# RWKV head sums as two single-pass products of a high and a low part, and an earlier low part in the MLP

**Profiler page.** The page is one execution under the profiler, slowest core; times in us unless marked ns, Lnnn a source line. Parts: engine busy times, 40 slices in busy tenths (PEclk is TensorE's granted clock), DMA queues, the critical chain, the costliest instruction groups (busy, mean ns, idle before and its releaser), DMA issues. The chain is left out here.

```text
span 2243.7 us, 50369 instructions
## 1 busy us (share of the span) xinstructions
PE 2165.4 (97%) x21706; PEld 2039.3 (91%) x21706; DVE 1201.1 (54%) x1716; ACT 553.0 (25%) x1026; POOL 528.0 (24%) x444
## 2 busy tenths in 40 slices
PE   8999999999999899999999999999999999999997
PEld 6899888888888798979999998899999999999997
DVE  5433643636436327353544226349396875867865
ACT  3211433424333221144211014214021121121123
POOL 0233301203022032112344420222132221222220
PEclk9999999999999999999999999999999999999999
DMA  8346512617146278136335555212122222222222
GB/s 306 140 133 133 137 48 76 133 60 176 48 122 108 35 184 252 54 128 225 135 94 93 198 94 188 94 47 72 57 85 85 89 84 85 83 85 86 85 81 80
DMA packets 111500, 252.28 MB, mean 112 GB/s; under 512 B 11936, under 2 KB 49184, under 8 KB 108448
## 3 DMA queue, kind: packets, MB, share of 16 engines
q1 hardware_dynamic: 72736, 165.66, 22.3%
q0 software_dynamic: 27840, 58.72, 13.2%
q10 hardware_dynamic: 10752, 25.35, 3.2%
HBM read 221.64 MB, written 86.77 MB: 137 GB/s over the span
## 5 line engine op out<-in xcount | busy, mean ns | idle before, releaser
L564 PE MATMUL ps<-A_s,w_split 128*128 128x364 f32 (+1 forms) x3888 | 699.5, 335 | 3.8 <-ACT zstg L2424 3.8
L564 PEld LDWEIGHTS ps<-A_s,w_split 128*128 128x128 f32 x3888 | 647.6, 189 | 31.7 <-issue 14.4
L564 PE MATMUL ps<-hid,msp 128*128 128x272 f32 (+4 forms) x2592 | 357.5, 299 | 11.2 <-DVE hid L1529 10.8
L564 PEld LDWEIGHTS ps<-hid,msp 128*128 128x128 f32 x2592 | 351.7, 189 | 16.2 <-issue 10.3
L479 POOL CAST w_split<-w_raw 128x1024 fp32r<-128x1024 f32 x78 | 88.0, 1128 | 953.6 <-issue 472.8
L556 POOL CAST msp<-mraw 128x512 fp32r<-128x512 f32 x212 | 163.7, 773 | 542.7 <-PE ps L564 530.0
L564 PE MATMUL ps<-B_s,w_split 128*128 128x364 f32 (+1 forms) x1728 | 288.2, 328 | 0.7 <-POOL w_split L481 0.7
L564 PEld LDWEIGHTS ps<-B_s,w_split 128*128 128x128 f32 x1728 | 286.7, 188 | 1.0 <-issue 1.0
L481 POOL TENSOR_TENSOR w_split<-w_raw,w_split 128x1024 fp32r<-128x1024 f32 x78 | 205.5, 2635 | 6.3
L564 PE MATMUL ps<-xb,msp 128*128 128x272 f32 x1536 | 200.2, 288 | 1.4 <-DVE F L1529 1.4
L564 PEld LDWEIGHTS ps<-xb,msp 128*128 128x128 f32 x1536 | 195.7, 188 | 1.6 <-issue 1.6
(11 more groups left out here) (260 smaller groups left out, 2561.5 us busy)
## 6 DMA issues: line engine op xcount, KB each, us to landing
w_raw<-w SPq DMA_DIRECT2D x80, 512.0 KB, 3.7
mraw<-w SPq DMA_DIRECT2D x100, 256.0 KB, 2.7
sums_up<-w POOLq DMA_DIRECT2D x24, 1024.0 KB, 9.3
mraw<-sums_up SPq DMA_DIRECT2D x64, 256.0 KB, 2.6
z<-zstg SPq DMA_DIRECT2D x83, 182.0 KB, 2.5
sums_down<-w POOLq DMA_DIRECT2D x28, 512.0 KB, 7.8
mraw<-sums_down SPq DMA_DIRECT2D x48, 256.0 KB, 3.0
F<-z SPq DMA_DIRECT2D x16, 546.0 KB, 7.3
```

Of the source, the lines that this page charges most:

```text
L564: return pe.matmul(out, lhsT, rhs, start=start, stop=stop, skip_group_check=skip)
```

**Old kernel.**

- median of 3 runs: 2244.88 us
- the profiled execution: its own time / span in the profile: 2245.65 us / 2243.7 us
- busy, share of the span: PE, PEld, DVE, ACT, POOL: 97%, 91%, 54%, 25%, 24%
- stretch 378 to 520 us (one pair): PE, DVE, ACT, POOL busy: 136.34, 68.23, 49.86, 26.77 of 142 us
- PE's waits from 1515 us on (MLP) for VectorE's `hid`: 10.8 us, 7 times, longest 2.2
- PE's waits in the whole span for the weight split (POOL): 0.7 us, once
- products with `bones`: 96 records, 259 to 808 us

**Task.**

```python
kk = kb * k_k
kk = kk / jnp.maximum(jnp.sqrt(jnp.sum(kk * kk, axis=-1, keepdims=True)), 1e-12)
kb = kb * (1.0 + (a - 1.0) * k_a)
ob, s_wkv_new = _rwkv7_scan(r, decay, kb, vb, -kk, kk * a, s_wkv)
ob = _head_norm(ob, RWKV_GN_EPS) * lnx_g + lnx_b      # subtracts the mean, divides by sqrt(var + eps)
ob = ob + jnp.sum(r * kb * r_k, axis=-1, keepdims=True) * vb
...
x = x + jnp.square(jax.nn.relu(hm @ w_up)) @ w_down
```

**Modification.** Each of the three sums now takes two tiles of type fp32r, a rounded high part (ScalarE writes it) and the remainder (VectorE subtracts), and makes two products with an fp32r copy of `bones`. The semaphore counts follow. The places of some `fill` steps, of the weight sums' issue and of one `lower` in the MLP move.

```diff
+            def head_sum(out, hi, lo, j):
+                mm(out, bones_r[:, :], hi[:, PIECES[j]], stop=False)
+                return mm(out, bones_r[:, :], lo[:, PIECES[j]], start=False)
 # finish(p), TensorE
-                fill(2)
+                fill(3)
                 for j in range(3):
-                    pe.wait_ge(csq_ready, 3 * p + j + 1)
-                    mm(sums(3, j), bones[:, :], Abuf[:, PIECES[j]]).then_inc(vr_done, 1)
-                    fill(1)
+                    pe.wait_ge(csq_ready, 6 * p + 2 * j + 2)
+                    pe.wait_ge(ctr_ready, 6 * p + j + 4)
+                    head_sum(sums(3, j), t3_r, Ab_r, j).then_inc(vr_done, 1)
+                    if j < 2:
+                        fill(1)
 # the pair, TensorE
-                    pe.wait_ge(kk_sq, 3 * p + j + 1)
+                    pe.wait_ge(kk_sq, 6 * p + 2 * j + 2)
+                    pe.wait_ge(kk_raw, 6 * p + j + 4)
                     pe.wait_ge(tanh_done, 6 * p + 2 * j + 2)
-                    mm(sums(0, j), bones[:, :], t6[:, PIECES[j]]).then_inc(kk_ss, 1)
+                    head_sum(sums(0, j), Ab_r, t6_r, j).then_inc(kk_ss, 1)
...
+        EXPS_AT, TERMS_AT = (1, 2, 4), (3, 5, 6)
                 for j in range(3):
                     if j:
-                        fill(4)
-                    pe.wait_ge(bon_prod, 3 * p + j + 1)
-                    mm(sums(3, j), bones[:, :], t5[:, PIECES[j]]).then_inc(bon_ss, 1)
-                fill(2)
+                        fill((4, 6)[j - 1])
+                    pe.wait_ge(exps_ready, 6 * p + TERMS_AT[j])
+                    pe.wait_ge(bon_prod, 6 * p + TERMS_AT[j])
+                    head_sum(sums(3, j), t3_r, t5_r, j).then_inc(bon_ss, 1)
 # the pair, VectorE
+                for j in range(3):
+                    c = PIECES[j]
+                    v.wait_ge(kk_sq, 6 * p + 2 * j + 2)
+                    tt(t6_r[:, c], t6[:, c], f32(Ab_r[:, c]), ALU.subtract).then_inc(kk_raw, 1)
...
-                for j in range(3):
-                    stream(p, j)
+                def bonus_lo(j):
+                    c = PIECES[j]
+                    v.wait_ge(exps_ready, 6 * p + TERMS_AT[j])
+                    tt(t5_r[:, c], t5[:, c], f32(t3_r[:, c]), ALU.subtract).then_inc(bon_prod, 1)
+
+                stream(p, 0)
+                stream(p, 1)
+                bonus_lo(0)
+                stream(p, 2)
+                bonus_lo(1)
+                bonus_lo(2)
...
                 for j in range(3):
+                    c = PIECES[j]
+                    v.wait_ge(csq_ready, 6 * p + 2 * j + 2)
+                    tt(Ab_r[:, c], Abuf[:, c], f32(t3_r[:, c]), ALU.subtract).then_inc(ctr_ready, 1)
 # the pair, ScalarE
                     act(t6[:, PIECES[j]], t5[:, PIECES[j]], ACT.Square).then_inc(kk_sq, 1)
+                    act(Ab_r[:, PIECES[j]], t5[:, PIECES[j]], ACT.Square).then_inc(kk_sq, 1)
...
+                    if j:
+                        bonus_hi(p, j - 1)
+                bonus_hi(p, 2)
...
                     act(Abuf[:, PIECES[j]], t1[:, PIECES[j]], ACT.Square).then_inc(csq_ready, 1)
+                    act(t3_r[:, PIECES[j]], t1[:, PIECES[j]], ACT.Square).then_inc(csq_ready, 1)
 # GpSimd, issue of the weight sums
-                for _ in range(1 if n < 21 else 2 if n < 34 else 0 if n < S_OUT - S_PW else min(1, 64 - done)):
+                for _ in range(1 if n < 34 else 0 if n < S_OUT - S_PW else 1 if n < S_CQ - S_PW + 10 else min(2, 64 - done)):
 # down_fast(i, o, d), VectorE
+                    if s == 3:
+                        v.wait_ge(m_lo, mlp_lows(i, o, d, 5))
+                        own.add(tt(tf, H22, tf, ALU.add))
+                        own.wait()
+                        lower(1, 1)
                     unit_lo(i, o, l + 4)
...
-                    if s == 3:
-                        v.wait_ge(m_lo, mlp_lows(i, o, d, 5))
-                        own.add(tt(tf, H22, tf, ALU.add))
-                    if s == 4:
-                        own.wait()
-                        lower(1, 1)
```

More of the change, by code:

```diff
@@ L198, in hybrid_step @@
         Abuf, Bbuf, t1, t5, t2, t3, t4, t6 = (F[:, k, :] for k in range(8))
+        Fr = at("Fr", [P, KT, TP], oF, F32R)
+        Ab_r, t5_r, t3_r, t6_r = (Fr[:, k, :] for k in (0, 3, 5, 7))
         NAR, TK, WU, TT, Xst, G0T, QT = [], [], [], [], [], [], []
@@ L217, in hybrid_step @@
         unit_b = at("unit_b", [P, C], oX + 4224, BF16)
+        bones_r = at("bones_r", [P, P], oX + 4352, F32R)
+        EXPS_AT, TERMS_AT = (1, 2, 4), (3, 5, 6)
         Pm, qd, ktok, vtok = ([at(f"{n}{i}", [P, RH, RC], (oE, oB + 10 * TB)[i] + 2048 * k) for i in range(2)]
@@ L1701, in carry, with f32 @@
                     tsc(Sst[:, n + 1, :], ps[:, b0 + 1 + c % 2, C * (c // 2):C * (c // 2) + C], PCs[:, n:n + 1], None, ALU.mult).then_inc(s_ready, 1)
+            def f32(x):
+                return x.bitcast(F32)
             def decays(p, j):
@@ L1720, in stream @@
                 v.wait_ge(kk_rn, 3 * p + j + 1)
-                v.wait_ge(exps_ready, 3 * p + j + 1)
+                v.wait_ge(exps_ready, 6 * p + EXPS_AT[j])
                 own.add(tt(t5[:, c], t5[:, c], t6[:, c], ALU.mult))
@@ L1797, in pair @@
                     stt(xm[:, p, PIECES[j]], t1[:, PIECES[j]], col("lb", p), sums(0, j), ALU.add, ALU.mult).then_inc(o_fin, 1)
+            own.add(tsc(bones_r[:, :], bones[:, :], 1.0, None, ALU.mult))
+            own.wait()
             for p in range(PAIRS):
@@ L2067, in _ @@
                     sample_norm(n)
-            def f32(x):
-                return x.bitcast(F32)
             def difference(k):
@@ L2597, in unit_in, with bonus_hi @@
                 act(TT[u][:, :, :, :], unit, ACT.Copy).then_inc(oc_ready, 1)
+            def bonus_hi(p, j):
+                a.wait_ge(bon_prod, 6 * p + EXPS_AT[j])
+                act(t3_r[:, PIECES[j]], t5[:, PIECES[j]], ACT.Copy).then_inc(exps_ready, 1)
             load(lw[:, :], A["wda"][:, 0:P], d_lora)
@@ L2609, in pair @@
                 for j in range(3):
-                    a.wait_ge(kk_raw, 3 * p + j + 1)
+                    a.wait_ge(kk_raw, 6 * p + j + 1)
                     act(t6[:, PIECES[j]], t5[:, PIECES[j]], ACT.Square).then_inc(kk_sq, 1)
+                    act(Ab_r[:, PIECES[j]], t5[:, PIECES[j]], ACT.Square).then_inc(kk_sq, 1)
                 reads(MARK[p, "lora"])
@@ L2632, in pair @@
                             act(t6[:, PIECES[i]], t6[:, PIECES[i]], ACT.Exp, scale=-0.5, bias=col("kkb")).then_inc(kk_rn, 1)
-                    a.wait_ge(exps_ready, 3 * p + j + 1)
+                    a.wait_ge(exps_ready, 6 * p + EXPS_AT[j])
                     n0, n1 = c.start // C, min(c.stop, SEQ) // C
@@ L2677, in pair @@
                 for j in range(3):
-                    a.wait_ge(ctr_ready, 3 * p + j + 1)
+                    a.wait_ge(ctr_ready, 6 * p + j + 1)
                     act(Abuf[:, PIECES[j]], t1[:, PIECES[j]], ACT.Square).then_inc(csq_ready, 1)
+                    act(t3_r[:, PIECES[j]], t1[:, PIECES[j]], ACT.Square).then_inc(csq_ready, 1)
                 for j in range(3):
```

**After the run.** Run time went up by 2.2%.

| | before | after |
|---|---|---|
| median | 2244.36 us (4 runs, 2238.01 to 2247.35) | 2292.04 us (4 runs, 2289.24 to 2295.32) |
| ratio, after to before | | 1.0217, 95% interval 1.0191 to 1.0243 |
| profiled execution: time / span | 2245.65 / 2243.7 us | 2292.07 / 2290.2 us |
| granted clock of TensorE, mean | 0.991 | 0.983 |

The kernel is 47.7 us slower, 2.2%. The page of after first: TensorE's busy time is no longer (2163.5 against 2165.4 us), so what was added is time in which it does nothing, and two slices show a lower clock. The last line ends with TensorE's idle time and what ended it.

A forecast was written before the change was run, and what follows sets the result against it. TensorE, busy 97% of the span, was taken to bound the kernel. Terms: 2244.9 - 9.3 + 13 - 5.5 = 2243.1 us, put at 2242.0 as waits tend to be partly absorbed by later slack; range 2233 to 2249.

The forecast's parts named there:

- The weight sums: Memory transfers forming MLP weight sums: their rearrangement moves transfers TensorE hardly waits for, so nothing was counted.
- slower rival: Bonus stretch: GpSimd's weight splits hold up VectorE, 2 us a pair, and later weight sums delay loads; 2251 us, slower 0.14.
- The cost of a sum: Head pairs on TensorE: two single-pass products should cost 0.35 us where one sum costs 0.61 us.
- The wait at the second bonus sum: Head pairs: TensorE newly waits for VectorE's low part, 2.3, 3.0, 4.9 and 2.8 us, together 13 us lost.
- The sum of the head sums: Four head pairs: 9.3 us gained by kk, bonus and variance sums, against 13 us lost in bonus waits.
- additional squares for kk and variance: Head pairs: VectorE and ScalarE idle long enough around kk and variance to hide their additional operations.
- kk and variance: Head pairs: kk, bonus and variance save about 0.77 us per three sums, 9.3 us over 12 such threes.
- The MLP: Six fast down projections: the earlier low hidden part shortens each TensorE wait of about 1.8 us by 0.9, 5.5 us gained.

**Why the prediction was wrong.**

The forecast was 2242.0 us, little changed from 2244.9; measured were 2292.04. The main cause is the one part of the change that the prediction counted as nothing: the new places of the transfers that form sums of MLP weight blocks in memory. They hold GpSimd, so that TensorE waits 28.1 us for weights that GpSimd has still to split, and they land so late that the loads of the MLP weights start late, which costs another 18.9 us. Point by point:

**The weight sums: counted as nothing, and the main cause.** The prediction said that the rearranged weight sums "move transfers that TensorE hardly waits for". The line that places their issue, put alone into the kernel before, makes it 2.05% or 45.5 us slower (2284.24 against 2238.7 us), where the whole change makes it 2.17% slower; with the old line the new kernel is 0.52% slower. The error was to read TensorE's waits of before (0.7 us for the weight split) as a property of the transfers, where it is one of their places. Two things depend on these places.

The first is GpSimd, which issues the transfers and also splits the weights, all in one stream. Transfers that add stand some 8 us apart there, a step that adds has one or two of them, and TensorE uses up a weight in 12 us. After each weight (a slot) GpSimd issues its steps. The old rule has 17 steps from slot 54 on, one a slot; the new one 30, with two a slot in the last six slots. So splits come up to 24 us apart, and TensorE waits for six of them. The second is SyncE, which holds back the first MLP load until every sum has landed. The last sum is issued at 1555 us and the load goes out at 1562.9 us; in the kernel before it went out at 1484.1 us. For this part the prediction's slower rival was right that later sums "delay loads"; it put 2251 us on that and a held-up VectorE together.

With copies instead of additions, in the same number and places (the sums of the down weights left out), the new kernel takes 2237.69 us: it is neither the places alone nor the bytes moved, but additions in these places. In the trace of before the cost on GpSimd was to be seen: 114.5 us of its idle time stand ahead of 20 of its 40 issues for the down sums.

**Part of it was a gain.** The new rule has fewer steps in the stretch of the head pairs, and these end sooner (1023.0 against 1035.0 us, with the old sums in both kernels). By the other traces with equal sums it is 12 to 20 us. I didn't count that either. It hides part of what the head sums cost, and the new kernel with copies keeps it: 0.9988 of before, against 1.0052 with the old line.

**The cost of a sum: right where TensorE doesn't wait.** A pair of single-pass products was put at 0.35 us and took 0.35, against 0.61 for the f32 sum; behind a wait it took 0.42.

**The wait at the second bonus sum: right in place and in total, the latter partly by luck, and short of its consequences.** In each pair of heads the second bonus sum now waits for a low part that VectorE makes only after the third piece. Forecast were 3.0, 2.3, 4.9 and 2.8 us in the four pairs, 13 in all; measured were 1.94, 4.02, 4.93 and 1.83, 12.7 in all. In the second pair 2.2 us came from a VectorE operation that took 2.70 us instead of about 0.5, which the prediction had only in its slower rival.

The sum of the head sums was put at 13 - 9.3 = 3.7 us of loss. With the old placing of the weight sums all three head sums cost 0.84% or 19 us (1.0052 against 0.9968 for the kernel before with only the earlier low part of the MLP). With the new placing they cost about half of that, some 10 us: the new kernel stands at 1.0217, and the kernel before with the new placing alone at 1.0205 without the 0.32% that the MLP move gains. Two terms were missing. Behind a wait of 4 us TensorE runs at a lower clock: granted 0.65 and 0.79 in the two 3 us windows behind it, and 18 products took 4.54 us instead of 3.02. And with the old placing TensorE's waits for ScalarE's reads of the side products rose from 3.7 to 8.7 us with the head sums, as ScalarE has nine more operations a pair. With the bonus sums undone, six more a pair are left and these waits are 9.7 us, so it is likely the additional squares for kk and variance, which the prediction took for hidden in idle time. The busy share says nothing on the order in ScalarE's stream.

That the wait is what costs is shown: with the ten fill steps between the bonus sums all ahead of the second, the same sums and operations take 2234.59 us instead of 2252.01. How much of that is the wait and how much the clock behind it stays open.

**kk and variance: gain of 6 us forecast, none measured.** With the bonus sums undone, the kernel stands at 0.9992 of before, the MLP move alone at 0.9968. The intervals (0.9969 to 1.0015, 0.9950 to 0.9986) overlap, so whether the two sums cost something stays open, but a gain of 6 us (0.994) lies outside.

**The MLP: right.** Forecast were 5.5 us gained by an earlier low part of the hidden block; in the traces it is 5.3 (728.3 against 723.0 us), and alone it makes the kernel 0.32% or 7 us faster. The wait shrank from about 1.8 to about 0.75 us, and is ended by the accumulator read that the prediction named.

The Trainium skill, "DMA: Bandwidth & Descriptors", section "SWDGE vs HWDGE vs iDMA", says that a transfer that accumulates can be issued from GpSimd alone. By that, such sums can't leave the engine that splits the weights here; no run tried it.

**What to carry to other kernels.**

When work that "nobody waits for" is moved, look at the engine that issues it: what stands behind it in its program order, and how much time there is until that is needed (here 12 us a weight, against 8 us for each adding transfer). Look as well for who waits until the work has landed: here one wait on SyncE stands ahead of all loads of the next stage. A wait in TensorE's stream costs more than its length where the clock falls with it (1.5 us more for 18 products behind a wait of 4.0 us), so fill work belongs ahead of the latest operand, not behind it. And a wait measured near zero says how well the present places fit, not that the places are free.

**What the runs showed of the hardware.**

- Adding transfers of 512 KB from GpSimd stand some 8 us apart and land in 7.7 us; copies of the same blocks are issued three in 2.3 us and land in 6.4 us. In one stretch the software queue carried 17.12 MB in 11596 packets with additions and 17.56 MB in 3806 with copies. That the number of packets is what holds GpSimd fits this, but was not tried by itself. The Trainium skill, "DMA: Bandwidth & Descriptors", section "Anatomy of one DMA — SWDGE (gpsimd) path", fits a transfer on this path as 2.0 us plus its bytes at 436 GB/s, an estimate of 3.2 us for 512 KB. In this kernel the memory-to-memory transfers took twice that and more (6.4 and 7.7 us), and the measurement decides.
- After 10.46 us of waiting for a weight, the granted clock in the next 6 us (1496 to 1502 us) was 0.63 on average, between the lower of the two levels (1.2 GHz) and the full clock (2.4 GHz). By the Trainium skill, "TensorE: Matmul & The Clock Gate", section "Part 1: The HAM clock gate", the clock has just these two levels and goes to the lower one when the array idles; the trace agrees.
- One VectorE operation on 324 columns took 2.70 us (415.16 to 417.86 us) where its counterpart in the kernel before took 0.49 us. It ran beside GpSimd's subtraction of a weight (415.13 to 417.51 us) and ended 0.35 us after it. That the one slowed the other was not tried.
